# Input projection and rates in plain fp32 on two 64-column tiles, with other scan loads put first on the sync queue

## The edit

The splits and their buffers go. Tokens are kept once (`xm`), weights are used as loaded from a ring of 12 slots instead of 4 to 7, and every step of a tile is two plain fp32 matmuls of 64 columns a bank, one for each half of the columns. Queries of both halves share one bank, so do the gMLP's `u` halves. The rates' product and bias take the same form. In the sync engine's order, the loads of pair 2's vectors and keys, eight row quarters, and the inverse blocks of pair 2 move ahead of the last gather and solve, and the later pairs' vectors and blocks and the first pieces of `w_out` are reordered.

```diff
-RING0, RINGR, RING1, RINGX = 3, 4, 4, 2
+RING0, RINGR, RING1 = 3, 4, 12
...
-            for done, n in enumerate(n for n in range(POOLED) if not by_scalar(n)):
-                slot = slot1(n)
...
-                G.tensor_copy(wh[slot], raw[slot]).then_inc(high_p, 1)
-                pool.wait_ge(high_p, done + 1)
-                G.tensor_tensor(wl[slot], raw[slot], wh[slot].bitcast(F32), ALU.subtract).then_inc(split_p, 1)
...
-                    pe.matmul(dst, wh[slot][:, c], high, start=k == 0, stop=False)
-                    pe.matmul(dst, wh[slot][:, c], rest, start=False, stop=False)
-                    mm = pe.matmul(dst, wl[slot][:, c], high, start=False, stop=k == KT - 1)
+                    for hs in heads:
+                        mm = pe.matmul(dst[hs, :], raw[slot][:, c][:, hs], tokens, start=k == 0, stop=k == KT - 1)
...
+            def queries():
...
+                    for k in (2 * x, 2 * x + 1):
+                        for g, hs in enumerate(heads):
+                            mm = pe.matmul(dst[hs, :], xm[:, k, ZW:ZW + T], raw[slot1(PLACE["q", g, x])][:, QW * (k % 2):QW * (k % 2) + QW],
+                                           start=k == 0, stop=k == KT - 1)
...
             def columns(kind, g, key):
...
-                        pe.matmul(dst, hi, wh[slot][:, c], start=k == 0, stop=False)
-                        pe.matmul(dst, lo, wh[slot][:, c], start=False, stop=False)
-                        mm = pe.matmul(dst, hi, wl[slot][:, c], start=False, stop=k == KT - 1)
+                        piece = raw[slot1(n)][:, w * (k % 2):w * (k % 2) + w]
+                        if kind == "v":
+                            parts = [(dst[hs, :], xm[:, k, ZW + T * h:ZW + T * h + T], piece) for h, hs in enumerate(heads)]
+                        elif kind == "u":
+                            parts = [(dst[hs, 0:w // 2], xm[:, k, ZW:ZW + T], piece[:, w // 2 * h:w // 2 * h + w // 2]) for h, hs in enumerate(heads)]
+                        else:
+                            parts = [(dst[a:b, 0:w], xm[:, k, OWN * W + a:OWN * W + b], piece) for a, b in ((0, T), (T, W))]
+                        for to, tokens, weights in parts:
+                            mm = pe.matmul(to, tokens, weights, start=k == 0, stop=k == KT - 1)
...
-                    pe.matmul(dst, lws[:, P * at:P * at + P], group(src, g), start=True, stop=False)
-                    sides = ind_r[0:2, a:b, None].to_broadcast([2, b - a, T])
-                    for part in range(2):
-                        mm = pe.matmul(dst, lwb_parts[0:2, P * (2 * part + at):P * (2 * part + at) + P], sides, start=False, stop=part == 1)
+                    sides = ind[0:2, a:b, None].to_broadcast([2, b - a, T])
+                    for h, hs in enumerate(heads):
+                        pe.matmul(dst[hs, :], lws[:, P * at + HD * h:P * at + HD * h + HD], group(src, g), start=True, stop=False)
+                    for h, hs in enumerate(heads):
+                        mm = pe.matmul(dst[hs, :], lwb[0:2, P * at + HD * h:P * at + HD * h + HD], sides, start=False, stop=True)
...
+                if j + 1 == BPAIRS:
+                    load_vectors(2)
+                    load_keys(2)
+                    sp.wait_ge(F["stored"], 16 * 4 * BPAIRS)
+                    there(sp, ("lw", j, 1))
+                    for i in range(8):
+                        whole_row(sp, i)
+                    load_blocks(2)
+                    load_late(1)
                 gather(j)
...
                 if j + 1 == BPAIRS:
-                    load_vectors(2)
-                    load_keys(2)
...
-                    for i in range(8):
-                        whole_row(sp, i)
+                    load_turned_blocks(2)
                 if j:
                     scatter(j - 1)
                 solve(j)
...
             for j in range(1, BPAIRS):
-                if j > 1:
+                if j > 3:
                     load_blocks(j)
                     load_late(j - 1)
+                if j > 2:
                     load_turned_blocks(j)
-                    if j + 1 < BPAIRS:
-                        load_vectors(j + 1)
-                        load_keys(j + 1)
                 if 1 < j < last:
                     for i in range(8 * j - 8, 8 * j):
                         whole_row(sp, i)
+                    load_vectors(j + 1)
+                    load_keys(j + 1)
                     if j == 2:
+                        load_blocks(3)
+                        load_late(2)
                         scatter(last)
                         features_stored(sp)
-                        for n in range(4):
-                            piece2(n)
+                    for n in ((), (), (0,), (1, 2), (3,))[j]:
+                        piece2(n)
...
-                for n in (4, 5):
-                    low(FIRST_LORA + 8 + 4 * j + n)
```

More of the change, by code:

```diff
@@ L22 @@
 F32 = mybir.dt.float32
-F32R = mybir.dt.float32r
 ALU = mybir.AluOpType
@@ L50 @@
 XW = ZW + P
+ROOM = 8 * 1024 + 32 * ZW
 TOK = NCK * T
@@ L81, in pieces_in_order @@
     order = [("t", 0, 0), ("t", 1, 0), ("t", 0, 1), ("t", 1, 1)]
-    order += [("q", g, x) for g in range(2) for x in range(8)]
+    order += [("q", g, x) for x in range(8) for g in range(2)]
     order += [("t", n, h) for n in range(2, LORA) for h in range(2)]
@@ L91 @@
 N1 = len(PIECES)
-FIRST_WIDE = PLACE["v", 0, 0]
 FIRST_LORA = PLACE["t", LORA, 0]
-POOLED = FIRST_LORA + 8
 WIDTH = dict(t=P, q=QW, v=512, u=512, rg=RGW)
 def slot1(n):
-    if PLACE["q", 0, 0] <= n <= PLACE["q", 1, 7]:
-        return n % (RING1 + RINGX + 1)
-    return (n - FIRST_WIDE + RING1) % (RING1 + RINGX) if FIRST_WIDE <= n < FIRST_LORA else n % RING1
+    return n % RING1
 def turn1(n):
@@ L168, in product_ends @@
     ends = {("z", n, 1): (1, PLACE["t", n, 1]) for n in range(NTILES)}
-    for kind, g, key in (("q", 0, ("q", 0)), ("q", 1, ("q", 1)), ("v", 0, ("v",)), ("u", 0, ("u",)), ("rg", 0, ("rg", 0)), ("rg", 1, ("rg", 1))):
+    for kind, g, key in (("q", 1, ("q",)), ("v", 0, ("v",)), ("u", 0, ("u",)), ("rg", 0, ("rg", 0)), ("rg", 1, ("rg", 1))):
         ends[key] = (1, PLACE[kind, g, 7])
@@ L197, in bank_uses @@
     tile(1)
-    add(("q", 0), 4, "s")
-    add(("q", 1), 5, "s")
+    add(("q",), 4, "s")
     add(("qT",), 6, "s")
@@ L354, in build_block @@
         f1 = lambda n, dt=F32: take(n, dt, first)
[L356 to L361, removed]
+        raw = [f1(PIECE) for _ in range(RING1)]
+        xm = f1(KT * XW).rearrange("p (k t) -> p k t", k=KT)
+        f1(ROOM - RING1 * PIECE - KT * XW)
         late_first = ExitStack()
[L363 to L366, removed]
+        take(2 * KT * P, F32, late_first)
         rows_s = take(RING0 * D, F32, late_first)
@@ L369, in build_block @@
         racc = rows_s[:, 0:D]
[L370 to L373, removed]
         rring = [rows_s[:, D + PIECE * b:D + PIECE * b + PIECE] for b in range(RINGR)]
@@ L410, in build_block @@
         HR, KS = f0(2 * T), f0(T)
-        lwb_parts, ind_r = f0(4 * P, F32R), f0(NI, F32R)
+        f0(4 * P + NI)
         lws, lwb = f0(3 * P), f0(2 * P)
@@ L476, in build_block @@
         rows_copied, rows_turned = sem("modulation_rows_copied"), sem("modulation_rows_on_partitions")
-        rawld = [sem(f"raw_slot_{b}_loaded") for b in range(RING1 + RINGX + 1)]
-        high_a, high_p = sem("high_parts_by_scalar"), sem("high_parts_by_pool")
-        split_p, split_v, used1 = sem("pieces_split_by_pool"), sem("pieces_split_by_vector"), sem("pieces_used")
+        rawld = [sem(f"raw_slot_{b}_loaded") for b in range(RING1)]
+        used1 = sem("pieces_used")
         setup, silu = sem("small_inputs_loaded"), sem("silu_steps")
         xld = [sem(f"tokens_slot_{b}_loaded") for b in range(2)]
-        xmod, xhigh, xsplit = (sem("tokens_" + n) for n in ("modulated", "high_part", "split"))
-        xmasked = sem("tokens_beyond_ends_cleared")
+        xmod, xmasked = sem("tokens_modulated"), sem("tokens_beyond_ends_cleared")
         mod_ev, v_mod = sem("modulation_copied"), sem("modulation_scales_ready")
@@ L489, in build_block @@
         A = {n: sem("gmlp_" + n) for n in ("load", "var", "std", "ln", "steps", "done", "receptance")}
-        F = {n: sem("features_" + n) for n in ("load", "bias", "weights", "convolved", "lora", "sums", "squares", "roots", "bonus",
+        F = {n: sem("features_" + n) for n in ("load", "weights", "convolved", "lora", "sums", "squares", "roots", "bonus",
                                                "late", "inner", "receptances", "scaled", "stored", "low_stored",
@@ L525, in full @@
             return filled[USES[key][0]]
[L527 to L532, removed]
         def wait_slot(eng, n):
@@ L538, in wait_slot, with wait_loaded @@
                 eng.wait_ge(used1, prior + 1)
[L539 to L547, removed]
+        def wait_loaded(eng, n):
+            eng.wait_ge(rawld[slot1(n)], 16 * turn1(n) + 16)
         def wait_piece2(eng, n):
@@ L559, in inst, with query @@
```

(132 more changed lines are left out.)

19 lines of the change are left out of this document (removed).

## The computation

```python
zl = jnp.matmul(xl * (1.0 + sc1) + sh1, w_in[l])
zc = jnp.matmul(xc * (1.0 + csc1) + csh1, w_in[l])
ya_l = chunk_gmlp(zl[..., :A_WIDTH], zl[..., A_WIDTH:b0], gm_ws[l], gm_bs[l])
yb_l, yb_c = rwkv_mixer(zl[..., b0:c0], zc[..., b0:c0], ...)   # convolution, low-rank rates, scan over both directions
yc_l, yc_c = na_mixer(zl[..., c0:], zc[..., c0:], rpb, ctx_out)
mix_l = jnp.matmul(jnp.concatenate([ya_l, yb_l, yc_l], axis=-1), w_out[l])
xl = layer_norm(ALPHA * xl + g1 * mix_l, ln1_g[l], ln1_b[l])
xl = layer_norm(ALPHA * xl + g2 * sq_relu_mlp(xl * (1.0 + sc2) + sh2, w_up[l], w_down[l]), ln2_g[l], ln2_b[l])
# in rwkv_project, the rates:
w_raw = w0[:, None, None, :] + jnp.einsum('bldr,drc->dblc', jnp.tanh(wd), w2)
a = jax.nn.sigmoid(a0[:, None, None, :] + jnp.einsum('bldr,drc->dblc', ad, a2))
```

## Where the time went without the edit

| | |
|---|---|
| median of 3 runs | 1501.66 us (1493.41 to 1503.43) |
| profiled execution | 1512.58 us; span of its slowest core 1508.9 us |
| spans of the 8 cores | 1483.8 to 1508.9 us |
| busy: PE, PEld, DVE, ACT, POOL | 1266.1, 882.8, 608.5, 313.7, 362.4 us |
| L893, L894, L895, 832 matmuls each | 300.0, 293.4, 293.0 us busy |
| L842 and L844, the splits on POOL | 34.2 and 79.5 us busy |
| L1829 on DVE, L1455 on ACT, the other splits | 79.2 and 66.8 us busy |
| HBM traffic | 333.79 MB read, 22.05 MB written |

### One profiled run, no edit

The page is one execution under the profiler, slowest core; times in us unless marked ns, Lnnn a source line. Parts: engine busy times, 40 slices in busy tenths (PEclk is TensorE's granted clock), DMA queues, the critical chain, the costliest instruction groups (busy, mean ns, idle before and its releaser), DMA issues.

```text
span 1508.9 us, 25571 instructions; the slowest of 8 cores (1483.8 to 1508.9 us)
## 1 busy us (share of the span) xinstructions
PE 1266.1 (84%) x11003; PEld 882.8 (59%) x11003; DVE 608.5 (40%) x1044; ACT 313.7 (21%) x565; POOL 362.4 (24%) x436
## 2 busy tenths in 40 slices
PE   3578899999988999999997777798986997666765
PEld 0235698999857988888886656575652332221211
DVE  0224667554466445877688623343424000000002
ACT  0113510001361133343324231232220000000000
POOL 1100053232004300969668657000000000000000
PEclk9679999788888999999998986897997999999999
DMA  9998799655482214322624688877899999999996
GB/s 303 321 299 285 237 290 279 209 169 180 156 268 71 57 42 138 134 71 101 208 95 135 204 239 296 262 242 248 275 335 350 339 341 340 344 342 340 342 339 251
DMA packets 103791, 357.50 MB, mean 237 GB/s; under 512 B 42668, under 2 KB 46264, under 8 KB 75520
## 3 DMA queue, kind: packets, MB, share of 16 engines
q1 hardware_dynamic: 87528, 296.95, 60.0%
q10 hardware_dynamic: 16152, 58.94, 12.0%
HBM read 333.79 MB, written 22.05 MB: 236 GB/s over the span
## 4 chain that ended last, share of the span: by engine, by line
PE 53%; DMA 29%; DVE 6%; POOL 4%; issue 3%; SPq 2%; ACT 1%; ACTq 0%; DVEq 0%; POOLq 0%
DMA buf<-w_down 11%; PE bank L893 10%; PE bank L894 9%; PE bank L895 9%; PE bank L1265 7%; DMA buf<-w_up 7%; DMA buf<-ada 6%; PE bank L1103 3%; POOL buf L865 2%; POOL buf L864 2%; PE bank L1068 2%; PE bank L980 2%; DMA buf<-adarows 1%; PE bank L1071 1%; SPq L717 1%
## 5 line engine op out<-in xcount | busy, mean ns | idle before, releaser
L1265 PE MATMUL bank<-buf 128*64 128x512 f32 x1152 | 275.5, 608 | 83.0 <-DMA buf<-w_down 41.0
L893 PE MATMUL bank<-buf 128*128 128x330 f32 (+1 forms) x832 | 300.0, 361 | 2.9 <-DVE buf L1803 1.6
L894 PE MATMUL bank<-buf 128*128 128x330 f32 (+1 forms) x832 | 293.4, 353 | 0.0
L895 PE MATMUL bank<-buf 128*128 128x330 f32 (+1 forms) x832 | 293.0, 352 | 0.0
L1265 PEld LDWEIGHTS bank<-buf 128*64 128x64 f32 x1152 | 76.8, 138 | 257.1 <-issue 110.1
L893 PEld LDWEIGHTS bank<-buf 128*128 128x128 f32 x832 | 165.3, 199 | 23.8 <-issue 11.8
L895 PEld LDWEIGHTS bank<-buf 128*128 128x128 f32 x832 | 165.2, 199 | 8.3
L894 PEld LDWEIGHTS bank<-buf 128*128 128x128 f32 x832 | 165.9, 199 | 6.9
L842 POOL CAST buf<-buf 128x1024 fp32r<-128x1024 f32 x30 | 34.2, 1139 | 395.8 <-DMA buf<-wst 395.8
L865 POOL TENSOR_TENSOR buf<-buf 68x30 f32<-68x30 f32 (+9 forms) x180 | 122.6, 681 | 14.1
L864 POOL TENSOR_TENSOR buf<-buf 68x30 f32<-68x30 f32 (+9 forms) x180 | 111.2, 618 | 14.1
(11 more groups left out here) (241 smaller groups left out, 1429.4 us busy)
## 6 DMA issues: line engine op xcount, KB each, us to landing
buf<-w_up SPq DMA_DIRECT2D x64, 1024.0 KB, 32.4
buf<-w_down SPq DMA_DIRECT2D x64, 1024.0 KB, 32.6
buf<-ada SPq DMA_DIRECT2D x32, 1024.0 KB, 10.4
buf<-adaquarters SPq DMA_DIRECT2D x32, 1024.0 KB, 19.8
buf<-adarows ACTq DMA_DIRECT2D x60, 512.0 KB, 6.6
buf<-wst SPq DMA_DIRECT2D x52, 512.0 KB, 5.0
buf<-w_out SPq DMA_DIRECT2D x16, 1024.0 KB, 16.5
buf<-wvu SPq DMA_DIRECT2D x16, 512.0 KB, 5.7
```

Of the source, the lines that this page charges most:

```text
L893: pe.matmul(dst, wh[slot][:, c], high, start=k == 0, stop=False)
L894: pe.matmul(dst, wh[slot][:, c], rest, start=False, stop=False)
L895: mm = pe.matmul(dst, wl[slot][:, c], high, start=False, stop=k == KT - 1)
L1265: mm = pe.matmul(dst[hs, :], lhs, piece[:, columns(b, h)], start=first, stop=last_one)
```

## A guess before measuring

The prediction took TensorE to bound the stretch the change acts on. Its terms summed as 1502 + 130 (tiles) + 12 (rates' biases) - 20 (waits) - 30 (scan) = 1594 us, range 1550 to 1632 us.

## On the chip

Run time went up by 7.3%.

The change made the kernel slower: the ratio of its time to that of before is 1.0731 (95% interval 1.0657 to 1.0806), about 110 us on 1502.55 us. The two undisturbed runs took 1608.5 and 1612.02 us; two further runs, disturbed by a lower clock on one die, pull the plain median to 1639.53 us and are left out of the ratio. The forecast was 1594 us.

The account below looks back on a forecast made before the run.

Parts of the forecast that it names:

- The splits are off the path: In attention and feature pairs: splits stood on engines that wait for TensorE, so removing them shortens this path little.
- The tiles' matmuls, 130 us: In the projection tiles: a step goes from 1.10 to 1.44 us, 0.34 us more, costing 130 us over 384 steps.
- The rates' biases, 12 us: In the six pairs: the rates' biases cost some 12 us more, 2 us a pair, an estimate.
- Queries, ring and gMLP, 20 us back: Around queries and gMLP: fewer query passes, a deeper ring and no splits remove waits, about 20 us back.
- The scan, 30 us back: In the scan: POOL's backlog is gone and the reordered queue lets pair 2 start, 30 us back.
- The tail, the MLP's stream of weights, only moves with its start: From about 1060 us: MLP weights stream near the DMA's limit, so this tail only shifts with its start.
- The rival in the forecast: In the tiles: two 64-column tiles overlap better, a step stays at 1.10 us, time 1455 us; chance 0.05 for over 1% faster.

## Afterwards

### Why the prediction came close, and which of its terms were wrong

The main cause of the outcome is the price of a projection step on TensorE. The change replaces three fp32r matmuls a bank by plain fp32, and a step (128 rows of weights against the 792 token columns) went from 1.10 to 1.34 us at the full clock. TensorE was already busy almost without a gap where 24 of the 26 tiles are computed. With the tiles' matmuls alone put back to three fp32r terms, on a copy rounded once so that no splits ran, the kernel took 1.0123 times the time of before instead of 1.0731, and 89.7 us left the three stages that hold those tiles: the attention, the four tiles behind the gMLP, and the features.

The forecast of 1594 us had this mechanism and this bound right, and the time, 1.0731 times 1502.55 us or 1612 us, lay in its range of 1550 to 1632 us. Its terms, one by one:

- **The splits are off the path.** It said that taking them away from VectorE, ScalarE and GpSimd would shorten the path little. Right: with three fp32r terms but without the splits, the three stages of the tiles took 213.9, 97.8 and 251.4 us, no less than the 212.0, 95.5 and 242.2 us of before with them. In the kernel after, VectorE fell from 39.28 to 30.72 us in a feature pair while the pair grew from 50 to 59 us.
- **The tiles' matmuls, 130 us. Mis-sized: about 90 us.** That is what left the stages with fp32r put back (89.7 us, of which about 10 are clock), and 0.24 us over 384 steps is 92 us. The step's plain fp32 price was taken from one isolated MLP piece, four matmuls in 1.86 us. That time holds the start and the end of a short run. A dense stretch of the same line in the trace of before, below, has 112 instructions in 24.18 us, 0.216 us each, so 1.73 us for eight of them. By that pace (2 x 792 columns at 0.216 us x 2 / 512 columns = 0.843 ns) the step is 1.34 us, which is what the kernel after shows.

```profile
1196.89 24.18 PE bank L1265 x112
```

  The Trainium skill's "TensorE: Matmul & The Clock Gate", section "Wait — 56ns, not 53.3ns?", gives the start-to-start time of dense matmuls at the full clock as the columns over 2.4 GHz plus about 2.5 ns, 215.7 ns for 512 columns. The trace has the same value, 0.216 us, but not the same quantity: it is an average over the instructions of two tiles that run together. On one tile of 128 columns, 48 instructions of plain fp32 took 16.04 us, 0.334 us each for 396 columns on average, about twice the 0.1675 us that this rule gives (an estimate from it).
- **The rates' biases, 12 us.** Near: with the tiles back in fp32r the features took 251.4 us against 242.2 us before, 9 us more, and that holds the rates. They were not tried alone.
- **Queries, ring and gMLP, 20 us back. Failed.** The stage up to the first attention scores gave 4.8 us back, and that of the gMLP and the receptances cost 17.5 us: 12.7 us lost instead of 20 won. The waits did go as said. The chain of waits of the kernel before has these three waits for loads in the second of the stages, 19.7 us together, and that of the kernel after has none:

```profile
411.73 6.40 DMA buf<-wvu
...
422.34 5.28 DMA buf<-wrg
...
444.04 8.02 DMA buf<-wrg
```

  What was left out of the sum are the receptances. Their 66 token columns became a matmul of 64 and one of 2, and these ran one after the other: 55.31 us, where one 66-column matmul a step takes 24.21 us. With that one matmul the stage fell from 83.5 to 52.3 us. Without these 31.2 us the two stages come to 18.5 us back, close to the 20.
- **The scan, 30 us back. Right in sign, wrong in part of the reason.** Between the features' last norm and the last row quarter 21.6 us came back (10.4 and 11.2 in its two stages). The forecast gave two reasons, a dissolved backlog of GpSimd and the reordered queue. With the old order of the queue put back 16.2 of the 21.6 us were lost again, so the queue is most of it; the other 5.4 us are not explained. The backlog did not dissolve: the queue issued no new blocks to GpSimd between 863.64 and 964.63 us, with GpSimd idle from 915 to 950 us, and the last two rounds of inverses still came during the scan, 40 and 90 us behind the last norm, where it had been 41 and 88 us.
- **The tail, the MLP's stream of weights, only moves with its start.** Right within 3.7 us: 353.6 us before, 357.3 us after.

Errors offset each other: the tiles were priced some 40 us too high, the receptances, not priced at all, cost 31 us, and the scan gave 8 us less than forecast. That the total came so near is in part luck. The rival in the forecast, two 64-column tiles that overlap better than in the MLP so that a step stays at 1.10 us, is ruled out by the step's 1.34 us; one 128-column matmul costs the same as the two of 64. That rival's 1455 us should read 1452 us by its own numbers, 1502 less 50.

The stages account for 95.5 us, by which the median core's last matmul moved, and not for all of the 110 us. The stages of before come from one profiled execution, which took 1512.58 us, where its four timed runs took 1493.41 to 1503.56 us; that of after took 1608.5 us, 95.9 us more. Which stage was long in that execution is not known, so some 14 us of the 110 us are not placed. Within both profiled executions the slowest core was one of the four that ran the attention at a granted clock of 0.81 for part of it.

### What to carry to other kernels

Where TensorE is the bound, price a change of number format by a dense stretch of the new form in the same trace, not by an isolated group, and price every product it touches, the small odd-shaped ones too: here a 2-column matmul beside a 64-column one took the group from 24.21 to 55.31 us. Splitting fp32 into three fp32r terms is worth its work on the other engines as long as those have room (1.10 against 1.34 us a step), and halving a plain fp32 matmul into two 64-column tiles gains nothing over one of 128. Of the column tiles side by side, 64 with 64 overlapped here, 64 with 32 and 64 with 2 did not: try the pair before counting on it.

### What the runs showed of the hardware

- Column tiles of unequal width did not overlap, with 448 moving columns in plain fp32. Two of 64 columns: 127 instructions in 24.22 us. 64 and 32: 56.14 us. 64 and 2: 55.31 us. All at a granted clock of 1.00.
- The granted clock fell to 0.81 for long stretches on some cores only. In the kernel after, an attention pair of core 4 took 56 us at 0.81, in the stretch below (length; PE, PEld, DVE, ACT, POOL busy; granted clock; DMA share; GB/s), and with 302 matmul instructions instead of 304 it took 46 us at 1.00, from 391 to 437 us:

```profile
289.00:345.00 56.00, 56.00 (x304) 29.36 (x305) 18.31 (x22) 4.18 (x10) 0.00 (x0) 0.81 0.51 151
```

  Cores 0, 1, 4 and 5 had it from 289 to 345 us, cores 2, 3, 6 and 7 stood at 1.00 there, in the kernel before as in the one after. The Trainium skill's "TensorE: Matmul & The Clock Gate", in a note at the end of the section "Seeing it yourself", names a current limiter that takes a whole die to 13/16, 0.81. The level agrees; that it takes the whole die does not show here, two cores of each die kept the full clock. Which cores have it differs between runs: in that of the kernel with one 128-column matmul, cores 2 and 3 (0.88 from 200 to 380 us) took 256 us for the attention and the others 240 to 243 us. With it the stage was 13 to 20 us longer.
- Other engines' instructions became shorter when the splits went: GpSimd's updates of the inverses from 681 to 569 ns on average (L865 before, L829 after), VectorE's row sums from 1603 to 1283 ns (L1817, L1753). In the kernel without splits but with three fp32r terms, VectorE's row sums took 1283 ns too, and GpSimd's updates 614 ns. So the row sums go with the splits and not with TensorE's format, and the updates only in part. No run isolated the reason.
